# Layer norms that subtract the mean from the sums in PSUM, and a last chunk summed by its own product

## The chip, the cores and the metric

The kernel runs on one core of a Trainium2 chip. The metric is the time of one execution on the device, in microseconds. The kernel before took 3549.63 us, the median of three runs (3541.72 to 3550.85).

## The reference, cut to what matters

The program is a stack of four transformer layers over 512 tokens of 1024 features, in fp32. The first two (`hybrid_layer`) use RMS norms and are untouched. The last two are a gated delta rule layer and a differential attention layer, each followed by a mixture of experts; after each of these four parts stands a layer norm with a residual:

```python
ALPHA = (2 * DEPTH) ** 0.25
LN_EPS = 1e-5

def layer_norm(x, g, b):
    xf = x.astype(jnp.float32)
    mu = jnp.mean(xf, axis=-1, keepdims=True)
    var = jnp.mean(jnp.square(xf - mu), axis=-1, keepdims=True)
    return ((xf - mu) * lax.rsqrt(var + LN_EPS) * g + b).astype(x.dtype)

def second_block(x, ...):
    h = x
    for layer in range(DEPTH):
        ...
        h = layer_norm(ALPHA * h + mix, ln_mix_g[layer], ln_mix_b[layer])
        ffn = hierarchical_moe(h, moe_w_group[layer], moe_w_expert[layer], moe_w13[layer], moe_w2[layer])
        h = layer_norm(ALPHA * h + ffn, ln_ffn_g[layer], ln_ffn_b[layer])
    return h
```

`hierarchical_moe` picks two of 32 experts for each token and works through blocks of 128 rows, one expert each.

## The kernel before

The activations `x` stay in SBUF with features on the partitions: 8 chunks of 128 features by 512 tokens (`x[:, k, :]`, `KD` = 8). Each engine has a program of its own (`blk.tensor` is TensorE, `blk.scalar` ScalarE, `blk.vector` VectorE, `blk.gpsimd` GpSimd, `blk.sync` the queue that loads weights), written out in order; the order of the work is that of the code. The engines meet through counting semaphores (`pe_done`, `act_done`, `dve_done`, `slot_used`). `seq.step("l0.sum")` names a count that an instruction brings its engine to, and `seq.at("l0.sum")` is the count to wait for. A weight product is three passes over operands split in a high and a low part (L731 to L733); a product with the matrix of ones (`ones`) is one fp32 matmul, which the trace shows as two passes, and leaves the sum over 128 partitions in every partition.

There are four layer norms: `l0` and `l1` after the mixing parts, `m0` and `m1` after the experts. In each:

- VectorE forms the residual of chunk k, ALPHA * x + result, from a PSUM bank (`add_mix`, L2601, named `r{k}`).
- The sum over all 1024 features goes to PSUM bank 7. In l0 and l1 VectorE first adds the chunks up, one by one as they come (`add_up`, L2087, into `total2` or `total3`, all in `arena`), and one product with ones (L798, in `added_sums`) follows the last addition. In m0 and m1 the sum is collected by other products (L1283, L1288) while the experts' rows are turned back, and the last of them is L1288.
- ScalarE copies bank 7, scaled by 1/D (or ALPHA/D), to SBUF (`rs_`, L1664, named `mu`).
- VectorE subtracts it from each chunk (`centre`, L2352, named `c{k}`), ScalarE squares the chunk (L1668), and TensorE adds up the squares by one product with ones for each chunk (`column_sums`, L805).
- ScalarE turns the sum of squares into the inverse deviation (L1671, L1674), VectorE multiplies the chunks by it (L2368), and ScalarE applies gain and bias (L1680).

In l0 and l1 all eight subtractions come behind the last residual. In m0 and m1 VectorE does residual k and then the subtraction of chunk k - 2. `idle_products` (L766) are products whose result nobody reads; two stand behind the sum in l0 and l1, into bank 5. After l0 and l1 TensorE computes the router's logits with small products of 36 columns (L1171), 32 in the first four chunks and 32 in the last four, before the experts are chosen and their weights loaded.

Of the kernel before, what the change touches and what calls it, by code (L numbers as in the profile page):

```python
# [23 lines left out]
ALU = mybir.AluOpType  # L24
ACT = mybir.ActivationFunctionType
# [5 lines left out]
D = 1024  # L31
KD = D // P
# [11 lines left out]
ALPHA = (2 * LAYERS) ** 0.25  # L44
# [157 lines left out]
def build(nc, ins, out, old, new):  # L202
    ctx = ExitStack()
    with ctx:
        def sb(name, shape, dt=F32):
            return ctx.enter_context(nc.sbuf_tensor(name, shape, dt))

        def semaphore(name):
            return ctx.enter_context(nc.semaphore(name))


        pe_done, act_done, dve_done, pool_done = (semaphore(n) for n in ("pe_done", "act_done", "dve_done", "pool_done"))
# [21 lines left out]
        psum = ctx.enter_context(nc.psum_tensor("psum", [P, 8, 512], F32))  # L234

        const = sb("const", [P, CC_COLS])
        def cc(name):
            return const[:, CC[name][0]:CC[name][1]]
        ident, ones, perm = cc("ident"), cc("ones"), cc("perm")
        small = sb("small", [P, max(SM_COLS, S2_COLS)])  # L240
        scratch = sb("scratch", [P, 4, 8], I32)
        def s2(name):
            return small[:, S2[name][0]:S2[name][1]]
# [17 lines left out]
        x = sb("x", [P, KD, T])  # L261
# [114 lines left out]
        eg_b, rs2, total2 = tg_b[0], K0_b, M_b[0]  # L376
# [31 lines left out]
        total3 = pda[:, 0]  # L408
# [293 lines left out]
        def _(pe):  # L702
            seq = Sequence(pe, settled, old, new, "pe", "slot", "split_pe")
# [91 lines left out]
            def added_sums(stage, acc, bank=7, done="ss", pre="acc"):  # L795

                pe.wait_ge(dve_done, seq.at(f"{stage}.{pre}"))
                pe.matmul(psum[:, bank, :], ones, acc, start=True, stop=True) \  # L798
                    .then_inc(pe_done, seq.step(f"{stage}.{done}"))
# [13 lines left out]
            for l in range(LAYERS):  # L813
              with seq.layer(l):
# [14 lines left out]
                for kv in range(2):  # L829
                    pe.wait_ge(dve_done, seq.at(f"fm.d{9 + kv}"))  # L830
                    pe.wait_ge(dve_done, seq.at(f"cmp.b{kv}"))
                    for s in range(2):
                        w = slot().rearrange("p (l c) -> p l c", c=P)
                        for i in range(8):
# [3 lines left out]
                                           start=(two == 0), stop=(two == 15))  # L838
# [90 lines left out]
                for r in range(8):  # L929
# [4 lines left out]
                    for n in LAST_PAIR_LAST:  # L934
                        br, k = n // 4, n % 4
# [37 lines left out]

            def layer_norm_sums(stage, sq, acc=None, banks=(7, 6)):
                if acc is not None:
                    added_sums(stage, acc, banks[0], done="sum")
                    idle_products(2, 5)
                column_sums(stage, sq, banks[1])
                if stage == "m0":
                    idle_products(5, 5)  # L980
# [394 lines left out]
            done = 0  # L1375
# [24 lines left out]
        def _(act):  # L1400
            seq = Sequence(act, settled, old, new, "act", "dma_h0", "dma_h1", "dma_b0", "dma_b1", "dma_b2", "dma_b3", "cast", "stream_act")
# [66 lines left out]
            for l in range(LAYERS):  # L1468
              with seq.layer(l):
# [83 lines left out]
                for t in (3, 0, 1, 2):  # L1553
                    act.activation(values[:, :, t, :], psum[:, 4 + t, 0:3 * P].rearrange("p (b c) -> p b c", b=3), ACT.Copy,
                                   scale=token_rs[:, t:t + 1]).then_inc(act_done, seq.step())
# [104 lines left out]

            def layer_norm(stage, which, sq_, rs_, banks=(7, 6)):

                act.wait_ge(pe_done, seq.at(f"{stage}.sum"))
                act.activation(rs_, psum[:, banks[0], :], ACT.Copy, scale=(ALPHA if stage in ("m0", "m1") else 1.0) / D) \  # L1664
                    .then_inc(act_done, seq.step(f"{stage}.mu"))
                for k in range(KD):
                    act.wait_ge(dve_done, seq.at(f"{stage}.c{k}"))
                    act.activation(sq_[:, k, :], x[:, k, :], ACT.Square) \  # L1668
                        .then_inc(act_done, seq.step(f"{stage}.sq{k}"))
                act.wait_ge(pe_done, seq.at(f"{stage}.ss"))  # L1670
                act.activation(rs_, psum[:, banks[1], :], ACT.Ln, bias=cc("lneps"), scale=1.0 / D) \  # L1671
                    .then_inc(act_done, seq.step())
                act.wait_ge(act_done, seq.so_far())
                act.activation(rs_, rs_, ACT.Exp, scale=-0.5).then_inc(act_done, seq.step(f"{stage}.rs"))  # L1674
                for k in range(KD):
                    if k == 4 and stage in ROUTED:
                        act.wait_ge(pe_done, seq.at(f"{ROUTED[stage]}.rc"))
                        act.activation(s2("ab")[:, 0:NT + 36], psum[:, 5, 0:NT + 36], ACT.Copy)                             .then_inc(act_done, seq.step(f"{stage}.rc"))
                    act.wait_ge(dve_done, seq.at(f"{stage}.n{k}"))
                    act.activation(x[:, k, :], x[:, k, :], ACT.Identity, bias=norm_rows[:, 2 * which + 1, k:k + 1],  # L1680
                                   scale=norm_rows[:, 2 * which, k:k + 1]).then_inc(act_done, seq.step(f"{stage}.x{k}"))
                    if stage == "m0" and k:
                        da_high(k - 1)
                if stage == "m0":
                    da_high(KD - 1)
# [338 lines left out]
        def _(dve):  # L2024
            seq = Sequence(dve, settled, old, new, "dve", "split", "stream_dve")
# [55 lines left out]
            def add_up(acc, src, k, first=0):  # L2081

                if k == first + 1:
                    dve.tensor_tensor(acc, src(first), src(k), ALU.add).then_inc(dve_done, seq.step())
                elif k > first:
                    dve.wait_ge(dve_done, seq.so_far())
                    dve.tensor_tensor(acc, acc, src(k), ALU.add).then_inc(dve_done, seq.step())  # L2087
# [258 lines left out]

            def centre(stage, k, rs_):

                dve.wait_ge(act_done, seq.at(f"{stage}.mu"))
                if stage in ("m0", "m1"):  # L2350
                    dve.wait_ge(dve_done, seq.at(f"{stage}.r{k}"))
                dve.tensor_tensor(x[:, k, :], x[:, k, :], rs_, ALU.subtract) \  # L2352
                    .then_inc(dve_done, seq.step(f"{stage}.c{k}"))

            def layer_norm(stage, rs_):

# [256 lines left out]
            for r in range(8):  # L2613
                dve.wait_ge(slot_used, seq.at(f"wo.t{r}"))
                add_mix("l0", r, psum[:, WO_BANK[r % 4], :])
                if r in (2, 3):
                    fold_router(f"m{r - 2}", 2 * (r - 2))
                seq.note(f"wo.d{r}")
                if r < 8 - HIGHS:
                    split_weights(1)  # L2620
                if r:
                    dve.wait_ge(dve_done, seq.at(f"l0.r{r}"))
                add_up(total2, lambda k: x[:, k, :], r)
            seq.note("l0.acc")
            layer_norm("l0", rs2)

            def experts(m):
# [226 lines left out]
            for r in range(8):  # L2854
                dve.wait_ge(slot_used, seq.at(f"wo2.t{r}"))
                add_mix("l1", r, psum[:, r % 4, :])
                seq.note(f"wo2.d{r}")
                if r < 8 - HIGHS:
                    split_weights(1)
                if r:  # L2860
                    dve.wait_ge(dve_done, seq.at(f"l1.r{r}"))
                add_up(total3, lambda k: x[:, k, :], r)
            seq.note("l1.acc")
            layer_norm("l1", rs3)
            experts("m1")

# [160 lines left out]
```

## Time and profile before

| | |
|---|---|
| median of 3 runs | 3549.63 us (3541.72 to 3550.85) |
| the profiled execution, span | 3550.9 us, with no time listed around it |
| TensorE busy | 3408.3 us (96%) |
| VectorE busy | 2485.3 us (70%) |
| ScalarE busy | 1888.2 us (53%) |
| GpSimd busy | 379.1 us (11%) |
| share of the chain that ended last | TensorE 87%, VectorE 6%, ScalarE 3%, issue 2%, DMA 1% |

The busy shares are means over the whole span. The chain that ended last is followed back from the last instruction, at each step to what released it; its shares say which engine the time went by. The timeline lists instructions in order of time with their start and length. The granted clock is that of TensorE, 1.00 being 2.4 GHz.

### The profile page before, as it was taken

What the parts mean: (1) busy time and instruction counts of PE and PEld (TensorE: products, weight loads), DVE (VectorE), ACT (ScalarE), POOL (GpSimd) and SP (SyncE); (2) the same over time, 40 slices, a digit from 0 to 9 for tenths busy, and PEclk for the clock granted to TensorE, in tenths of its full rate; (3) what the DMA queues carried; (4) which work ended last, traced back from release to release, by engine and by line L of the source; (5) the groups of instructions that cost most, each with busy time, mean ns of one, the idle gap of its engine ahead of it and who ended that gap; (6) DMA issues with size and microseconds to landing.
All of it is one profiled execution on the core that took longest, in us unless ns stands there. A gap on an engine that the chain in (4) does not pass through costs nothing.

```text
span 3550.9 us, 50016 instructions
## 1 busy us (share of the span) xinstructions
PE 3408.3 (96%) x16710; PEld 2674.1 (75%) x16710; DVE 2485.3 (70%) x3707; ACT 1888.2 (53%) x2964; POOL 379.1 (11%) x371
## 2 busy tenths in 40 slices
PE   8999999999999999999989998999999999999997
PEld 6766788787766788787778876888888676778885
DVE  6676577727677577726656547999999556579996
ACT  5666422325566422324542335888888446268885
POOL 0010100001010100001034201111111000011110
PEclk9999999999999999999999998999999999899999
DMA  4211232232211222222200007999999321189995
GB/s 163 78 43 51 75 101 95 89 100 77 78 43 54 77 95 95 92 97 86 83 30 1 7 18 260 358 364 368 358 372 386 122 72 35 42 296 371 388 382 199
DMA packets 161082, 541.88 MB, mean 153 GB/s; under 512 B 28192, under 2 KB 28192, under 8 KB 160800
## 3 DMA queue, kind: packets, MB, share of 16 engines
q1 hardware_dynamic: 141408, 510.37, 40.0%
q0 software_dynamic: 16256, 16.84, 1.4%
q10 hardware_dynamic: 3264, 12.58, 0.9%
q8 instruction: 100, 1.64, 0.2%
q14 instruction: 54, 0.44, 0.0%
HBM read 547.02 MB, written 34.60 MB: 164 GB/s over the span
## 4 chain that ended last, share of the span: by engine, by line
PE 87%; DVE 6%; ACT 3%; issue 2%; DMA 1%; POOL 0%; ACTq 0%; SPq 0%; POOLq 0%; DVEq 0%
PE psum L731 24%; PE psum L733 23%; PE psum L732 23%; PE psum L1031 4%; PE psum L881 2%; PE psum L913 2%; PE psum L895 1%; PE psum L1222 1%; DVE arena L2063 1%; PE psum L805 1%; PE psum L1228 1%; DMA arena<-rows_out_m 1%; PE psum L1171 1%; DVE arena L2391 1%; ACT highs L1420 1%
## 5 line engine op out<-in xcount | busy, mean ns | idle before, releaser
L2742 DVE TENSOR_TENSOR ew_r<-arena,ehigh_r 128x1024 fp32r<-128x1024 f32 x648 | 750.5, 1219 | 25.6 <-ACT ehigh_r L1887 25.2
L1420 ACT ACTIVATE highs<-ring 128x1024 fp32r<-128x1024 f32 x292 | 308.4, 1057 | 683.7 <-PE psum L733 677.9
L1887 ACT ACTIVATE ehigh_r<-arena 128x1024 fp32r<-128x1024 f32 x648 | 632.3, 1053 | 37.1 <-DVE arena L2733 24.0
L2035 DVE TENSOR_TENSOR ring_rounded<-ring,highs 128x1024 fp32r<-128x1024 f32 x292 | 358.4, 1228 | 417.6 <-ACT highs L1420 417.5
L733 PE MATMUL psum<-oab_r,ring_rounded 128*128 128x512 f32 x1424 | 563.8, 396 | 0.0
L731 PE MATMUL psum<-oab_r,highs 128*128 128x512 f32 x1360 | 558.6, 411 | 5.1 <-DVE fm_r L2255 4.3
L732 PE MATMUL psum<-h_r,highs 128*128 128x512 f32 x1232 | 484.3, 393 | 0.0
L731 PE MATMUL psum<-ehigh_r,xT_high_r 128*128 128x512 f32 x864 | 352.9, 408 | 12.9 <-issue 6.6
L733 PE MATMUL psum<-ehigh_r,xT_low_r 128*128 128x512 f32 x864 | 341.2, 395 | 0.0
L732 PE MATMUL psum<-ew_r,xT_high_r 128*128 128x512 f32 x864 | 339.6, 393 | 0.0
L731 PEld LDWEIGHTS psum<-oab_r,highs 128*128 128x128 f32 x1360 | 256.2, 188 | 92.1 <-issue 33.4
L733 PEld LDWEIGHTS psum<-oab_r,ring_rounded 128*128 128x128 f32 x1424 | 268.8, 189 | 59.0
L732 PEld LDWEIGHTS psum<-h_r,highs 128*128 128x128 f32 x1232 | 232.1, 188 | 44.4 <-issue 1.0
L731 PEld LDWEIGHTS psum<-ehigh_r,xT_high_r 128*128 128x128 f32 x864 | 164.3, 190 | 45.9 <-issue 15.3
L733 PEld LDWEIGHTS psum<-ehigh_r,xT_low_r 128*128 128x128 f32 x864 | 163.9, 190 | 38.5
L732 PEld LDWEIGHTS psum<-ew_r,xT_high_r 128*128 128x128 f32 x864 | 164.6, 191 | 31.9
L731 PE MATMUL psum<-ehigh_r,hT_high_r 128*128 128x512 f32 x432 | 170.4, 394 | 4.4 <-DVE hT_low_r L2755 4.4
L1031 PE MATMUL psum<-arena 128*128 128x128 f32 x1216 | 156.4, 279 | 14.8 <-issue 5.1
L733 PE MATMUL psum<-ehigh_r,hT_low_r 128*128 128x512 f32 x432 | 169.3, 392 | 0.0
L1031 PEld LDWEIGHTS psum<-arena 128*128 128x128 f32 x1216 | 146.8, 193 | 28.9 <-issue 16.8
L732 PE MATMUL psum<-ew_r,hT_high_r 128*128 128x512 f32 x432 | 167.6, 388 | 0.0
L582 POOL TENSOR_TENSOR x<-x,arena 128x512 f32<-128x512 f32 x32 | 52.6, 1670 | 938.4 <-DVE arena L2063 938.4
(383 smaller groups left out, 6249.4 us busy)
## 6 DMA issues: line engine op xcount, KB each, us to landing
arena<-in_moe_w SPq DMA_DIRECT2D x648, 512.0 KB, 5.9
ring<-in_wstream SPq DMA_DIRECT2D x312, 512.0 KB, 3.4
arena<-rows_out_m ACTq DMA_DIRECT2D x8, 1024.0 KB, 8.1
rows_in_m<-arena ACTq DMA_DIRECT2D x4, 1024.0 KB, 4.0
x<-in_xT SPq DMA_DIRECT2D x8, 256.0 KB, 7.2
result<-x SPq DMA_DIRECT2D x8, 256.0 KB, 2.1
const<-in_const SPq DMA_DIRECT2D x1, 1112.5 KB, 9.6
arena<-rows_in_m,arena POOLq DMA_INDIRECT x58, 6.4
```

Source lines behind the costliest of these rows:

```text
L582: pool.tensor_tensor(x[:, k, :], x[:, k, :], src[:, k, :], ALU.add) \
L731: pe.matmul(acc, lhs[0], rhs[0], start=start, stop=False)
L732: pe.matmul(acc, lhs[0], rhs[1], start=False, stop=False)
L733: return pe.matmul(acc, lhs[1], rhs[0], start=False, stop=stop)
L805: mm = pe.matmul(psum[:, bank, :], ones, src[:, k, :], start=(i == 0), stop=(i == KD - 1))
L881: pe.matmul(psum[:, 2 * (p % 2) + g, 0:width(p)], q[:, qt * P:(qt + 1) * P], keys, start=True, stop=True).then_inc(pe_done, seq.step(f"h{p ...
L913: mm = pe.matmul(acc, values[:, KEYS[kind], kts[i], dims], ptbuf[:, u, i * P:(i + 1) * P], start=first and i == 0, stop=last and i == n - 1)
L1031: mm = pe.matmul(psum[:, bank, c], lhsT[:, c], rhs[:, c], start=True, stop=True)
L1420: act.activation(highs[:, r % HIGHS, :], ring[:, r, :], ACT.Copy) \
L1887: act.activation(ehigh_r[p], ew[:, p, :], ACT.Copy).then_inc(expert_cast[mi], 1)
L2035: dve.tensor_tensor(ring_r[:, c % R, :], ring[:, c % R, :], high.bitcast(F32), ALU.subtract).then_inc(weights_split, seq.step(ch="split"))
L2742: TT(ew_r[p], ew[:, p, :], ehigh_r[p].bitcast(F32), ALU.subtract).then_inc(expert_split[mi], 1)
```

## The change

Two edits. First, the sum over the features in l0 and l1: VectorE's running sum stops at chunk 6, and TensorE makes two products with ones into bank 7, one of the running sum and one of chunk 7 of `x`. Second, in all four layer norms ScalarE's scaled copy goes, and VectorE's subtraction becomes an instruction that reads the sum in PSUM, multiplies it by -1/D (or -ALPHA/D) and adds the chunk; it now waits for TensorE's sum and for its chunk's residual.

```diff
 def layer_norm_sums(stage, sq, acc=None, banks=(7, 6)):
     if acc is not None:
-        added_sums(stage, acc, banks[0], done="sum")
+        pe.wait_ge(dve_done, seq.at(f"{stage}.acc"))
+        pe.matmul(psum[:, banks[0], :], ones, acc, start=True, stop=False)
+        pe.wait_ge(dve_done, seq.at(f"{stage}.r{KD - 1}"))
+        pe.matmul(psum[:, banks[0], :], ones, x[:, KD - 1, :], start=False, stop=True) \
+            .then_inc(pe_done, seq.step(f"{stage}.sum"))
         idle_products(2, 5)
...
 def layer_norm(stage, which, sq_, rs_, banks=(7, 6)):        # ScalarE
-    act.wait_ge(pe_done, seq.at(f"{stage}.sum"))
-    act.activation(rs_, psum[:, banks[0], :], ACT.Copy, scale=(ALPHA if stage in ("m0", "m1") else 1.0) / D) \
-        .then_inc(act_done, seq.step(f"{stage}.mu"))
     for k in range(KD):
         act.wait_ge(dve_done, seq.at(f"{stage}.c{k}"))
...
 def centre(stage, k, rs_):                                   # VectorE
-    dve.wait_ge(act_done, seq.at(f"{stage}.mu"))
-    if stage in ("m0", "m1"):
-        dve.wait_ge(dve_done, seq.at(f"{stage}.r{k}"))
-    dve.tensor_tensor(x[:, k, :], x[:, k, :], rs_, ALU.subtract) \
-        .then_inc(dve_done, seq.step(f"{stage}.c{k}"))
+    dve.wait_ge(pe_done, seq.at(f"{stage}.sum"))
+    dve.wait_ge(dve_done, seq.at(f"{stage}.r{k}"))
+    dve.scalar_tensor_tensor(x[:, k, :], psum[:, 7, :], -(ALPHA if stage in ("m0", "m1") else 1.0) / D,
+                             x[:, k, :], ALU.mult, ALU.add).then_inc(dve_done, seq.step(f"{stage}.c{k}"))
...
-                if r:
+                if 0 < r < KD - 1:
                     dve.wait_ge(dve_done, seq.at(f"l0.r{r}"))
-                add_up(total2, lambda k: x[:, k, :], r)
-            seq.note("l0.acc")
+                if r < KD - 1:
+                    add_up(total2, lambda k: x[:, k, :], r)
+                    seq.note("l0.acc")
             layer_norm("l0", rs2)
```

The last hunk stands once more for l1, with `total3` and `l1`.

TensorE at the end of l0's last output tile: the last weight product, the sum over the features, the idle products, the column sums of the squares and the router's first product. `arena` holds the running sum and, in the column sums, the squares. Before:

```order
L733 MATMUL psum<-zo_high_74,ring_rounded 128x512
L798 MATMUL psum<-arena,const 128x512 [waits dve_done]
L766 MATMUL psum<-const 128x512 x2
L805 MATMUL psum<-arena,const 128x512 [waits act_done] x8
L1171 MATMUL psum<-small,x 128x36 [waits dve_done]
```

And now:

```order
L733 MATMUL psum<-zo_high_74,ring_rounded 128x512
L977 MATMUL psum<-arena,const 128x512 [waits dve_done]
L979 MATMUL psum<-x,const 128x512 [waits dve_done]
L766 MATMUL psum<-const 128x512 x2
L805 MATMUL psum<-arena,const 128x512 [waits act_done] x8
L1175 MATMUL psum<-small,x 128x36 [waits dve_done]
```

One product became two, each with a wait for VectorE: the first for the running sum, the second for the last residual.

VectorE at the same place: the last two residuals, the additions into the running sum, the eight subtractions and the first multiplication by the inverse deviation, before:

```order
L2601 SCALAR_TENSOR_TENSOR x<-x,psum 128x512 [waits slot_used]
L2087 TENSOR_TENSOR arena<-arena,x 128x512 [waits dve_done]
L2601 SCALAR_TENSOR_TENSOR x<-x,psum 128x512 [waits slot_used]
L2087 TENSOR_TENSOR arena<-arena,x 128x512 [waits dve_done]
L2352 TENSOR_TENSOR x<-x,arena 128x512 [waits act_done] x8
L2368 TENSOR_TENSOR x<-x,arena 128x512 [waits pe_done,dve_done,act_done]
```

And now:

```order
L2601 SCALAR_TENSOR_TENSOR x<-x,psum 128x512 [waits slot_used]
L2088 TENSOR_TENSOR arena<-arena,x 128x512 [waits dve_done]
L2601 SCALAR_TENSOR_TENSOR x<-x,psum 128x512 [waits slot_used]
L2352 SCALAR_TENSOR_TENSOR x<-psum,x 128x512 [waits dve_done,pe_done] x8
L2368 TENSOR_TENSOR x<-x,arena 128x512 [waits pe_done,dve_done,act_done]
```

The last addition is gone, and the subtractions follow the residual and wait for TensorE instead of ScalarE.

VectorE in m0, where residuals and subtractions alternate, before:

```order
L2601 SCALAR_TENSOR_TENSOR x<-x,psum 128x512 [waits pe_done]
L2777 TENSOR_SCALAR arena<-const,arena 128x128 [waits act_done]
L2601 SCALAR_TENSOR_TENSOR x<-x,psum 128x512 [waits pe_done] x2
L2352 TENSOR_TENSOR x<-x,arena 128x512 [waits dve_done,act_done]
L2601 SCALAR_TENSOR_TENSOR x<-x,psum 128x512 [waits pe_done]
```

And now:

```order
L2601 SCALAR_TENSOR_TENSOR x<-x,psum 128x512 [waits pe_done]
L2778 TENSOR_SCALAR arena<-const,arena 128x128 [waits act_done]
L2601 SCALAR_TENSOR_TENSOR x<-x,psum 128x512 [waits pe_done] x2
L2352 SCALAR_TENSOR_TENSOR x<-psum,x 128x512 [waits dve_done,pe_done]
L2601 SCALAR_TENSOR_TENSOR x<-x,psum 128x512 [waits pe_done]
```

Nothing changes its place in m0 and m1; the subtraction has another form and waits for TensorE.

## Rows read from the trace of the kernel before

**Rows 1.** The page: span, and the engines' shares of the chain that ended last.

```profile
span 3550.9 us, 50016 instructions
...
PE 87%; DVE 6%; ACT 3%; issue 2%; DMA 1%; POOL 0%; ACTq 0%; SPq 0%; POOLq 0%; DVEq 0%
```

**Rows 2.** The chain in order of time: start, length, engine, tile, line.

```profile
2113.66 7.13 PE psum L805 x16
```

**Rows 3.** The timeline of l0: start, length, engine, line, operation, out<-in, count.

```profile
2104.14 0.69 DVE L2087 TENSOR_TENSOR arena<-arena,x 128x512 f32<-128x512 f32 x1
...
2108.25 0.39 PE L732 MATMUL psum<-zo_low,highs 128*128 128x512 f32 x1
...
2108.48 0.40 PE L733 MATMUL psum<-zo_high,ring_rounded 128*128 128x512 f32 x1
2108.92 0.69 DVE L2601 SCALAR_TENSOR_TENSOR x<-x,psum 128x512 f32<-128x512 f32 x1 [4.08 <-PE psum L733]
2109.71 0.69 DVE L2087 TENSOR_TENSOR arena<-arena,x 128x512 f32<-128x512 f32 x1
...
2110.46 1.12 PE L798 MATMUL psum<-arena,const 128*128 128x512 f32 x2 [1.58 <-DVE arena L2087]
...
2111.62 0.60 ACT L1664 ACTIVATE arena<-psum 128x512 f32<-128x512 f32 x1 [11.40 <-PE psum L798]
...
2112.25 4.90 DVE L2352 TENSOR_TENSOR x<-x,arena 128x512 f32<-128x512 f32 x8 [1.85 <-ACT arena L1664]
...
2112.97 4.84 ACT L1668 ACTIVATE arena<-x 128x512 f32<-128x512 f32 x8 [0.76 <-DVE x L2352]
...
2113.66 7.13 PE L805 MATMUL psum<-arena,const 128*128 128x512 f32 x16 [0.36 <-ACT arena L1668]
```

**Rows 4.** The timeline of l1, VectorE.

```profile
3062.98 0.69 DVE L2601 SCALAR_TENSOR_TENSOR x<-x,psum 128x512 f32<-128x512 f32 x1 [4.04 <-PE psum L733]
...
3066.31 4.90 DVE L2352 TENSOR_TENSOR x<-x,arena 128x512 f32<-128x512 f32 x8 [1.85 <-ACT arena L1664]
```

**Rows 5.** The timeline of m0.

```profile
2785.03 1.28 DVE L2601 SCALAR_TENSOR_TENSOR x<-x,psum 128x512 f32<-128x512 f32 x2
...
2786.31 0.60 ACT L1664 ACTIVATE arena<-psum 128x512 f32<-128x512 f32 x1 [1.52 <-PE psum L1288]
2786.94 0.69 DVE L2352 TENSOR_TENSOR x<-x,arena 128x512 f32<-128x512 f32 x1 [0.63 <-ACT arena L1664]
```

**Rows 6.** The timeline of m1.

```profile
3528.88 1.28 DVE L2601 SCALAR_TENSOR_TENSOR x<-x,psum 128x512 f32<-128x512 f32 x2
...
3529.61 0.60 ACT L1664 ACTIVATE arena<-psum 128x512 f32<-128x512 f32 x1 [0.96 <-PE psum L1288]
3530.24 0.69 DVE L2352 TENSOR_TENSOR x<-x,arena 128x512 f32<-128x512 f32 x1
...
3531.44 0.68 DVE L2352 TENSOR_TENSOR x<-x,arena 128x512 f32<-128x512 f32 x1
```

**Rows 7.** VectorE's forms that read PSUM: by line (ns, min/median/max), then the timeline.

```profile
L2601 DVE SCALAR_TENSOR_TENSOR x<-x,psum x32: 677/686/690, 2069.2 to 3535.6; 128x512 f32<-128x512 f32 x32
...
L2063 DVE SCALAR_TENSOR_TENSOR arena<-psum,small,arena x14: 737/740/751, 811.1 to 1618.5; 128x512 f32<-128x512 f32 x14
...
811.05 2.73 DVE L2063 SCALAR_TENSOR_TENSOR arena<-psum,small,arena 128x512 f32<-128x512 f32 x4 [4.62 <-ACT arena L1463]
```

**Rows 8.** L1171 in l0; then stretches, where the granted clock stands third from the end.

```profile
2120.63 3.66 PE L1171 MATMUL psum<-small,x 128*128 128x36 f32 x32
...
2125.41 7.00 PE L1171 MATMUL psum<-small,x 128*128 128x36 f32 x32
...
2120.00:2124.00 4.00, 4.00 (x33) 3.56 (x32) 1.79 (x3) 2.38 (x4) 0.00 (x0) 1.00 0.00 0
...
2128.00:2132.00 4.00, 4.00 (x20) 4.00 (x21) 1.41 (x3) 2.15 (x3) 0.00 (x0) 0.50 0.00 0
3532.00:3536.00 4.00, 4.00 (x6) 1.51 (x6) 4.00 (x8) 2.13 (x4) 0.00 (x0) 0.60 0.00 0
```

More of the change, by code:

```diff
@@ L2859, in _ @@
                     split_weights(1)
-                if r:
+                if 0 < r < KD - 1:
                     dve.wait_ge(dve_done, seq.at(f"l1.r{r}"))
-                add_up(total3, lambda k: x[:, k, :], r)
-            seq.note("l1.acc")
+                if r < KD - 1:
+                    add_up(total3, lambda k: x[:, k, :], r)
+                    seq.note("l1.acc")
             layer_norm("l1", rs3)
```

## The prediction

> **What bounds the kernel now.** I read the page first: its engine chain. TensorE holds 87% of the chain that ended last and VectorE and ScalarE 9% together, over a span of 3550.9 us [rows 1]. The change touches neither the weight products nor the experts, only the four layer norms, so the second view is that chain in order of time: there the column sums of the squares in a layer norm stand on it, 7.13 us of TensorE in l0 [rows 2]. A layer norm is thus a place where nothing else runs, and what is cut from its serial steps should come off the whole. The third view is the timeline, stage by stage, since each norm has its own limit.
>
> In l0 [rows 3] the steps are a strict ladder. The last output tile's last pass starts at 2108.48; the last residual (L2601) runs from 2108.92 to 2109.61; the last addition into the running sum (L2087) from 2109.71 to 2110.40; the product with ones (L798) from 2110.46 to 2111.58, before which TensorE stood 1.58 us; the scaling copy to SBUF on ScalarE (L1664) starts at 2111.62; the first subtraction of the mean (L2352) at 2112.25; the first square (L1668) at 2112.97; the first column sum (L805) at 2113.66. l1 repeats it: from the start of the last residual to the first subtraction it takes 3066.31 - 3062.98 = 3.33 us, and in l0 2112.25 - 2108.92 = 3.33 us too [rows 3, 4].
>
> In m0 and m1 VectorE alternates residuals and subtractions, and only the first subtraction waits for the mean. In m0 two residuals start at 2785.03 and end at 2786.31, ScalarE's copy starts at 2786.31, and the subtraction at 2786.94 [rows 5]. In m1 the residuals end at 3530.16, the copy had started at 3529.61 already, and the subtraction starts at 3530.24 [rows 6]: the mean was nearly in time there.
>
> **The change part by part.**
>
> The running sum's last addition goes, once in l0 and once in l1. On the ladder it occupies from the start of the last residual plus 0.79 us (2109.71 - 2108.92) to its own end, and all behind it comes 2109.71 - 2108.92 = 0.79 us earlier, since the residual now releases TensorE directly. In exchange TensorE runs two products instead of one. The first needs the sum of chunks 0 to 6, whose last addition started at 2104.14 and took 0.69 us, so it was ready 4 us before TensorE gets there [rows 3]. It can start one spacing behind the last pass: 2108.25 to 2108.48 is 0.23 us in a run of these passes, so 2108.71; a product with ones is two passes, and a pass costs (7.13 - 1.12)/14 = 0.43 us, from L805's sixteen and L798's two. Two passes end their issue at 2108.71 + 0.86 = 2109.57. The second product waits for the residual (ends 2109.61, plus the 0.06 us that L798 took after its release) and starts at 2109.67. So the added product lies wholly beside VectorE's last residual, with 0.10 us to spare; without that cover it would cost 0.86 us. Sum ready at 2109.67 + 1.12 = 2110.79.
>
> ScalarE's scaled copy goes, four times. In l0 the subtraction then starts at 2110.79 plus the 0.04 us after a release (2108.92 against 2108.48 + 0.40), so 2110.83 against 2112.25: 1.42 us, which is the addition's 0.79 and the copy's 2112.25 - 2111.62 = 0.63. What is late next: the two idle products (L766) behind the sum. They now issue from 2109.67 + 0.86 = 2110.53 to 2112.25, and the first square is ready at 2113.66 - 1.42 = 2112.24. It is a tie, so I book 1.41 us. From there TensorE paces the sums (16 passes in 7.13 us, 0.43 each, 0.86 a chunk) while VectorE delivers a chunk each (4.90 - 0.69)/7 = 0.60 us, and all that follows moves with it. l1 has the same distances: 1.41 us again.
>
> In m0 the new subtraction starts when the sum is ready. ScalarE took it at 2786.31, and the residual before lets VectorE go at 2785.03 + 2 x 0.60 = 2786.23; so 2786.31 against 2786.94, 0.63 us. In m1 the sum is there at 3529.61, and VectorE is free at 3528.88 + 1.20 = 3530.08 against 3530.24: 0.16 us [rows 5, 6]. ScalarE's own 0.60 us a copy is worth nothing more, because it waits for VectorE's chunks afterwards.
>
> The 32 subtractions change their form: from two SBUF inputs to PSUM first, a constant, and SBUF second. Before has no such form with a constant. One neighbour is the residual, with x first and PSUM second: median 686 ns, and 1.28 us for two, a spacing of 0.59 to 0.60 [rows 6, 7]. The other has PSUM first and a scalar from SBUF: median 740 ns, and 2.73 us for four, so (2.73 - 0.74)/3 = 0.66 us [rows 7]. The subtraction now takes 0.60 us. I take 0.60, as the residual has the constant and the same three tensors. Nothing of this length goes faster than 0.60 in these rows, so a gain is excluded. The dear end is 0.06 us an instruction. In m0 and m1 the first six of the eight subtractions are on the path (a residual and a subtraction alternate in 1.20 us, 3530.24 to 3531.44 [rows 6], slower than TensorE's 0.86 a chunk; the last three come at 0.60, and TensorE queues); in l0 and l1 only the first. That makes 14 and 0.9 us at most.
>
> The Trainium skill, page VectorE: DVE Perf Modes, section on the TRN2 errata, has a rule against this change: a VectorE instruction that reads PSUM pays a fixed 120 cycles where one from SBUF pays 58, and its section Rules for kernel authors advises a copy to SBUF first where many operations read the result, which is what the removed copy did. By it, as an estimate, 62 cycles at its 0.96 GHz are 65 ns, 14 of them 0.9 us, and the gain would be 2.7 us. The trace disagrees on the residual (686 ns with PSUM, and 0.60 us spacing) and would agree on the 740 ns form.
>
> **Sum.** 1.41 + 1.41 + 0.63 + 0.16 = 3.6 us; with the dear form 2.7 us. The profiled execution has a span of 3550.9 us, and no time is listed around it; it is as slow as the slowest of the three runs (3550.85), so the sum gives 3547.3 for a repeat of it. Against the median of the runs, 3549.63, it is 3546.0, which I predict. The three runs lie 9 us apart, over twice the sum. 0.3% is 10.6 us, about what a measurement of this kernel can tell from no change: 3539.0 and 3560.3 are the bounds of the three chances.
>
> **The clock.** After the sums come 32 small products of L1171 in 3.66 us while the granted clock is 1.00 (2.4 GHz), and the next 32 take 7.00 us at 0.50 (1.2 GHz) [rows 8]. So where the clock falls is worth 3.3 us a stage, as much as the whole sum. Before it fell in l0 TensorE had had the 1.58 us stop, the idle and column sums, and a lot of small products. The change takes the stop down to about 0.1 us and leaves the rest. I book nothing, in either direction.
>
> **The rivals.**
>
> A. The clock stays up. If the shorter stop keeps 2.4 GHz through the second lot of L1171 in l0 and l1, each gains 7.00 - 3.66 = 3.3 us on top: 3.6 + 6.7 = 10.3 us, 3539.3. For it: that the stop is gone. Against: it lies 15 us ahead of the fall, and small products stand right before it.
>
> B. The subtractions are dear, as the page has it or as L2063 shows: 2.7 us, 3546.9. Only beyond 0.26 us more each, a spacing of 0.86, would 14 of them eat the gain; no row of PSUM reads is near that.
>
> C. It does not arrive. The norms come earlier, but the clock falls earlier too, and the small products, which TensorE bounds, lose what was won: 3549.6. For it: the same number of small passes follows a shorter stretch of sums. Against: l0 has a whole lot of them at full clock with time to spare.
>
> D. The other side: the clock falls into the column sums. Place: L805 in l0 and l1, 7.13 us at 1.00. At half clock they take 14.3, 7.1 us more in each, so 14.3 - 3.6 = 10.7 us slower, 3560.3. It decides from the point where a quarter of the passes, 4 of 16 in each stage, run at 0.50 (a quarter of 7.1 us, twice, is 3.6). For it: m1's sums had a mean clock of 0.60 in 3532 to 3536 [rows 8]. Against: both l norms ran theirs at 1.00 after a longer stop than they will have now.
>
> **How the numbers follow.** My forecast, 3.6 us, has 0.50; B 0.17; C 0.15; A 0.12; D 0.06. All but A and D lie within 0.3%. A is at the bound, and the spread of runs can carry some of the forecast over it: faster 0.13. Of D's 0.06 most is a partial fall: slower 0.04. Same 0.83. The range holds forecast, B and C with the runs' spread around them, and reaches towards A: 3538 to 3553. For the forecast alone it would be 3541 to 3550.
>
> **What would show it.** The subtraction row in l0 should start 1.9 us after the last residual's start (3.33 - 1.42) and in l1 as well; TensorE's first product of the pair should start 0.23 us after the last pass, with next to no stop between the pair; the subtractions should be 686 ns with 4.90 us for eight (740 ns and 5.4 us speak for B); in m0 the first subtraction follows the residuals by 0.0 to 0.1 us, without ScalarE. The sums should still be 7.13 us. The forecast is wrong if L1171's two lots no longer take 3.7 and 7.0 us (A, C, D), or if the norms get shorter by this much and the time between the first norm and the end does not.

## The result, and the profile after

The changed kernel took 3535.27 us, the median of seven runs (3533.31 to 3542.66), beside 3544.33 us for seven runs of the kernel before. The ratio is 0.9975, with a 95% interval of 0.9965 to 0.9985: 9 us faster, somewhere from 5 to 12. The forecast was 3.6 us and 3546.0, in a range that ended at 3538. The sign was right, the size was not, and the time fell below the range.

The page of the profile after differs little from that of [rows 1]:

```profile
span 3540.8 us, 50032 instructions
PE 3404.3 (96%) x16714; PEld 2670.5 (75%) x16714; DVE 2484.0 (70%) x3705; ACT 1886.8 (53%) x2960; POOL 381.2 (11%) x371
...
PE 87%; DVE 6%; ACT 3%; issue 2%; DMA 1%; POOL 0%; ACTq 0%; SPq 0%; POOLq 0%; DVEq 0%
```

The ladder of l0, to be laid beside [rows 3], in the timeline of the kernel after (start, length, engine, line, operation, out<-in, count, idle time before):

```profile
2103.35 0.39 PE L733 MATMUL psum<-zo_high,ring_rounded 128*128 128x512 f32 x1
2103.58 1.02 PE L977 MATMUL psum<-arena,const 128*128 128x512 f32 x2
2103.78 0.69 DVE L2601 SCALAR_TENSOR_TENSOR x<-x,psum 128x512 f32<-128x512 f32 x1 [4.07 <-PE psum L733]
2104.52 1.12 PE L979 MATMUL psum<-x,const 128*128 128x512 f32 x2
2105.48 1.88 PE L766 MATMUL psum<-const 128*128 128x512 f32 x4
2105.68 4.87 DVE L2352 SCALAR_TENSOR_TENSOR x<-psum,x 128x512 f32<-128x512 f32 x8 [1.22 <-PE psum L979]
2106.41 4.81 ACT L1669 ACTIVATE arena<-x 128x512 f32<-128x512 f32 x8 [11.32 <-DVE x L2352]
2107.20 7.03 PE L805 MATMUL psum<-arena,const 128*128 128x512 f32 x16
...
2114.26 0.69 ACT L1672 ACTIVATE arena<-psum,const 128x512 f32<-128x512 f32 x1 [3.05 <-PE psum L805]
```

Count from the start of the last residual (L2601): the first subtraction comes after 1.90 us instead of 3.33, the first column sum after 3.42 instead of 4.74, ScalarE's logarithm after 10.48 instead of 11.91. The product of the running sum (L977) starts 0.23 us behind the last weight pass, and no idle time stands before L979. In l1 the distances are the same to 0.02 us. The subtraction's line, over all four norms (ns, min/median/max):

```profile
L2352 DVE SCALAR_TENSOR_TENSOR x<-psum,x x32: 677/678/691, 2105.7 to 3527.4; 128x512 f32<-128x512 f32 x32
```

So in l0 and l1 the serial steps did what the prediction said, and nearly to the hundredth; only the first column sum is 0.1 us behind its step, which is regained by the logarithm. What it did not say is where the rest of the 9 us is. First, what is no effect of the change: the two profiles already differ by 2108.92 - 2103.78 = 5.1 us when l0's last residual starts, in layers whose instructions are the same. One place is around 690 us, where TensorE ran at a mean granted clock of 0.66 in the one and 1.00 in the other (stretches with busy time of PE, PEld, DVE, ACT, POOL, then the granted clock, DMA share and GB/s). Before:

```profile
690.00:700.00 10.00, 7.46 (x20) 5.90 (x21) 4.83 (x7) 2.48 (x4) 0.00 (x0) 0.66 0.16 52
```

After:

```profile
690.00:700.00 10.00, 8.44 (x37) 6.92 (x38) 5.30 (x7) 3.10 (x5) 0.00 (x0) 1.00 0.32 98
```

A pair of profiles can thus not be subtracted from end to end. It has to be read in stretches between two steps of the same work, and over several executions. This is what the experiments were laid out for: each gives a profile and 10 to 12 timed runs, beside 34 or 35 timed runs of the kernel before on the same chip.

### The profile page after: what moved, and what is told of

It is laid out like the page before. It is cut to its first block, busy times and chain, and to the rows that moved or that the text cites. A ratio compares the mean times of both kernels' runs of the same rounds, so it can differ in the third digit from the quotient of the medians.

```text
span 3540.8 us, 50032 instructions
## 1 busy us (share of the span) xinstructions
PE 3404.3 (96%) x16714; PEld 2670.5 (75%) x16714; DVE 2484.0 (70%) x3705; ACT 1886.8 (53%) x2960; POOL 381.2 (11%) x371
## 4 chain that ended last, share of the span: by engine, by line
PE 87%; DVE 6%; ACT 3%; issue 2%; DMA 1%; POOL 0%; ACTq 0%; SPq 0%; POOLq 0%; DVEq 0%
PE psum L731 24%; PE psum L733 23%; PE psum L732 23%; PE psum L1035 4%; PE psum L881 2%; PE psum L913 2%; PE psum L895 1%; PE psum L1226 1%; DVE arena L2064 1%; PE psum L1232 1%; DVE arena L2391 1%; DMA arena<-rows_out_m 1%; PE psum L1175 1%; PE psum L1325 1%; PE psum L805 1%
## 5 line engine op out<-in xcount | busy, mean ns | idle before, releaser
L731 PE MATMUL psum<-ehigh_r,xT_high_r 128*128 128x512 f32 x864 | 352.1, 408 | 10.2 <-DVE xT_low_r L2747 6.3
L1035 PE MATMUL psum<-arena 128*128 128x128 f32 x1216 | 156.6, 280 | 14.8 <-issue 5.1
```

The costliest lines, as they stand in the source:

```text
L731: pe.matmul(acc, lhs[0], rhs[0], start=start, stop=False)
L1035: mm = pe.matmul(psum[:, bank, c], lhsT[:, c], rhs[:, c], start=True, stop=True)
```

## The experiments

Three explanations stood against each other. *Ladder alone*: the change is worth its serial steps, and the rest is the luck of seven runs. *Stop*: TensorE's 1.58 us stop before the sum brought the clock down in the router's products, and its end gives the clock back. *Timing*: whatever shortens the norm shortens the time at the lower clock behind it. Every "give or take" below is a 95% interval.

**The kernel before, again.**

> The kernel before, unchanged, timed against itself. Every theory: ratio 1.000 and a difference of medians under 3 us. A larger difference says how much of the 9 us may be chance. Its profile, beside that of the kernel before already shown, tells how far two executions of one program differ in the two RMS-norm layers, where the pair shown differed by 5.3 us with equal code.

Ratio 0.9999 (0.9991 to 1.0008): no difference, as it should be. The runs of this kernel lie 14 to 15 us apart in each set of 34 or 35, and seven runs of each kernel leave an interval of over 3 us on either side. The two profiles of this one program differ by 0.9 us when l0's last residual starts.

**One edit at a time.** `e2_sum_only` keeps ScalarE's copy and the old subtraction:

```diff
-    added_sums(stage, acc, banks[0], done="sum")
+    pe.wait_ge(dve_done, seq.at(f"{stage}.acc"))
+    pe.matmul(psum[:, banks[0], :], ones, acc, start=True, stop=False)
+    pe.wait_ge(dve_done, seq.at(f"{stage}.r{KD - 1}"))
+    pe.matmul(psum[:, banks[0], :], ones, x[:, KD - 1, :], start=False, stop=True) \
+        .then_inc(pe_done, seq.step(f"{stage}.sum"))
```

> Only the first edit: the running sum stops at chunk 6 and TensorE makes two products; ScalarE's scaled copy stays. Ladder alone: 0.79 us in l0 and in l1, 1.6 us faster. Clock theory (TensorE's 1.58 us stop before the sum is what brings the clock down in the router's products, and this edit is the one that removes it): 1.6 plus the 5 us that the sum leaves unexplained, about 6.5 us faster. Untouched-stage theory (the rest comes from stages whose instructions did not change): no telling by this edit, 1.6 to 6.

Ratio 0.9995 (0.9986 to 1.0003), 1.6 us faster by the means of all runs, give or take 1.6. `e3_psum_only` is the changed kernel with this hunk, and the last addition on VectorE, put back.

> Only the second edit: the subtraction reads the sum in PSUM and ScalarE's copy goes; the running sum still takes all eight chunks on VectorE, so TensorE still stops 1.58 us before the sum. Ladder alone: 0.63 + 0.63 + 0.63 + 0.16 = 2.0 us faster. Clock theory: 2.0 us too, nothing more, since the stop stays. If instead this one has 6 us or more, the unexplained part hangs on the second edit.

Ratio 0.9997 (0.9988 to 1.0006), 0.8 us faster, give or take 2.0. In the profiles the first subtraction starts 2.53 us after the last residual's start with the first edit alone and 2.70 with the second, against 3.33: 0.80 and 0.63 us, as the ladder has it. The 6.5 us that the stop theory wanted of the first edit did not come. The two edits one at a time give 2.4 us together, give or take 2.5, and both at once 4.3, give or take 2.9, on this chip: that the two are worth more together than their sum is not shown.

**The changed kernel, again, on two chips.**

> The changed kernel once more. Ladder alone: 3.6 us faster than before. Clock theory: about 9 us again, the two edits adding up (6.5 + 2). Chance: anything between, and then the first measurement was at the end of its interval. In the profile the norms' steps should be those of the first (first subtraction 1.91 us after the last residual's start).

Ratio 0.9988 (0.9978 to 0.9999).

> The changed kernel on the same chip as the three others, for the comparison: 4 to 9 us faster than before by the two measurements so far; 2.8 on the ladder in l0 and l1, 0.3 in m0 and m1, the rest the clock's share.

Ratio 0.9979 (0.9971 to 0.9988). Over the three measurements the changed kernel has 30 runs with a mean of 3539.2 us, and the kernel before 111 with 3546.1: 6.8 us faster, give or take 1.6. So the first 9 us were partly luck, and still the ladder's 3 us are not the whole.

**The stop filled, in the kernel before.**

```diff
 if acc is not None:
+    idle_products(1, 5)
     added_sums(stage, acc, banks[0], done="sum")
```

> The kernel before with one more idle product (two passes, 0.86 us) in l0 and l1 ahead of the sum, inside TensorE's 1.58 us stop. The ladder cannot move: the sum still waits for VectorE. Stop theory (the stop is what brings the clock down in the router's products): the clock stretch at 1.2 GHz in l1 gets shorter than the 17.1 us of both profiles of before, and from the last residual of l1 to its first expert product it takes 57 to 58.5 us instead of 60.3; 2 to 4 us faster in all. Rival, timing alone (the low stretch gets shorter because the norm's steps lie earlier relative to it, whatever fills them): 60.3 us there and no change in all.

Ratio 1.0007 (0.9996 to 1.0018). The idle time before the sum fell from 1.58 to 0.71 us in l1 (timeline):

```profile
3052.88 1.02 PE L766 MATMUL psum<-const 128*128 128x512 f32 x2
...
3054.61 1.13 PE L798 MATMUL psum<-arena,const 128*128 128x512 f32 x2 [0.71 <-DVE arena L2088]
```

and in l1 from the last residual to the first expert product it took 60.5 us as before, where the stop theory asked for 57 to 58.5. The runs were 0.9 us slower, give or take 3.3, which leaves little of the 2 to 4 us gain that this theory wanted. In l0 of this profile the router's products ended 1.2 us earlier than in the three other profiles with the old norm; that is one execution, and it leans towards the stop theory. Against it speaks `e3_psum_only`: it kept the 1.58 us stop, and its clock fell as late behind the last residual as in the changed kernel (16.6 us in l0, 16.1 in l1, see below).

**The stop back, in the changed kernel.** The product of the running sum is left out, so the mean in l0 and l1 is taken from chunk 7 alone.

```diff
 pe.wait_ge(dve_done, seq.at(f"{stage}.acc"))
-pe.matmul(psum[:, banks[0], :], ones, acc, start=True, stop=False)
 pe.wait_ge(dve_done, seq.at(f"{stage}.r{KD - 1}"))
-pe.matmul(psum[:, banks[0], :], ones, x[:, KD - 1, :], start=False, stop=True) \
+pe.matmul(psum[:, banks[0], :], ones, x[:, KD - 1, :], start=True, stop=True) \
```

> The changed kernel without the product of the running sum in l0 and l1, so that the mean there is taken from chunk 7 alone (that part of the computation is left out). The ladder stays that of the changed kernel, since this product lay beside VectorE's residual: first subtraction 1.91 us after the last residual's start. TensorE stops about 0.9 us there again. Stop theory: part of the clock's gain is lost, 57 us or more from the last residual of l1 to its first expert product, against 55.1 and 55.6 in the two profiles of the changed kernel. Timing alone: 55.1 to 55.6 again and the time of the changed kernel. If the first subtraction is later or earlier than 1.91, the added product was not hidden.

Ratio 0.9976 (0.9966 to 0.9985), 8.4 us faster than before, give or take 2.6, and so no slower than the changed kernel. TensorE stood 0.87 us before the remaining product:

```profile
2109.46 1.10 PE L978 MATMUL psum<-x,const 128*128 128x512 f32 x2 [0.87 <-DVE x L2600]
...
2110.59 3.08 DVE L2351 SCALAR_TENSOR_TENSOR x<-psum,x 128x512 f32<-128x512 f32 x5 [1.28 <-PE psum L978]
```

The first subtraction comes 1.97 us after the last residual's start, against 1.91 with the product: the added product is hidden, as predicted. From l1's last residual to its first expert product it took 56.4 us, below the 57 that the stop theory asked for and above the 55.1 to 55.6 of the timing theory; so by this number both theories missed. By the timed runs, and by the clock's fall (16.6 us after the last residual in l0 and 16.1 in l1, as in e4), the end of such a stop is not what the gain comes from.

**By norms.** `g3_l_norms_only` has the old copy and subtraction in m0 and m1, `g4_m_norms_only` has them in l0 and l1, with the old sum there. VectorE's side (ScalarE's copy is put back in the same norms):

```diff
 def centre(stage, k, rs_):
+    if stage not in ("l0", "l1"):          # g4: ("m0", "m1")
+        dve.wait_ge(act_done, seq.at(f"{stage}.mu"))
+        dve.wait_ge(dve_done, seq.at(f"{stage}.r{k}"))
+        dve.tensor_tensor(x[:, k, :], x[:, k, :], rs_, ALU.subtract) \
+            .then_inc(dve_done, seq.step(f"{stage}.c{k}"))
+        return
```

> The changed kernel with the copy and the old subtraction put back in m0 and m1. Ladder: m0 and m1 are worth 0.2 each by the profiles taken so far, so 2.8 us faster than before on the ladder, and with the clock's share in l0 and l1 about 5, like the changed kernel within 0.5 us. If the prediction's 0.63 us for m0 holds, 0.8 us less than the changed kernel; no measurement of the whole time tells these apart, the profile's m0 does: 2.27 us from its first residual to its first subtraction at full clock, 2.8 if the clock is low there.

> The kernel before with only m0 and m1 changed. Ladder: 0.3 us (0.8 by the prediction), no change that can be measured. A gain of 2 us or more would say that the unexplained part lies in m0 and m1. Profile: first subtraction 2.1 us after the first residual in both, residuals and subtractions alternating in 1.20 us; l1 as in the kernel before, 60.3 us from its last residual to its first expert product.

Ratios 0.9983 (0.9974 to 0.9992) and 0.9997 (0.9988 to 1.0006): 7.2 us faster, give or take 2.3, and 1.3, give or take 2.3. The gain is in l0 and l1. From m0's first residual to its first subtraction it takes 2.10 us in g4; with the old form it took 2.27 in the kernel before run again and in e2, 2.42 in g3, and 2.82 in the first profile and in g1. In m1 it is 2.14 in g4 against 2.27. So m1 is worth 0.1 us, and m0 0.2 to 0.7, by execution. One number missed: g4, whose l1 is that of the kernel before, took 58.6 us there instead of 60.3, so this stretch is not the same in every execution of one program.

**Does it pay to shorten the norm further, or to lengthen it?** Three variants of the changed kernel. In `h1_pair_of_squares` VectorE adds the last two squares and TensorE makes seven column sums:

```diff
+    dve.wait_ge(act_done, seq.at(f"{stage}.sq{KD - 1}"))
+    dve.tensor_tensor(squares[:, KD - 2, :], squares[:, KD - 2, :], squares[:, KD - 1, :], ALU.add) \
+        .then_inc(dve_done, seq.step(f"{stage}.pair"))
```

> The changed kernel, and in l0 and l1 VectorE, idle after its eight subtractions, adds the last two squares, so that TensorE makes seven column sums instead of eight. Ladder: the added pair is ready 8.2 us after the last residual's start (last square 6.81, its 0.63 us, the addition's 0.69), before TensorE has done the first six (3.42 + 6 x 0.86 = 8.6), so the seventh ends 0.86 us earlier than the eighth did: ScalarE's logarithm starts 9.6 us after the last residual's start instead of 10.5. 1.7 us faster than the changed kernel on the ladder; with timing alone as the cause of the clock's share, 2 to 3.5. If VectorE's addition is late instead, the logarithm stays at 10.5 or later.

The logarithm came at 9.63 us, as expected, in both norms. In l0's timeline of this kernel VectorE's addition (L2368) is over 0.4 us before TensorE's last sum begins:

```profile
2107.81 0.69 DVE L2368 TENSOR_TENSOR arena<-arena 128x512 f32<-128x512 f32 x1 [0.69 <-ACT arena L1677]
2108.90 1.02 PE L987 MATMUL psum<-arena,const 128*128 128x512 f32 x2
```

And the kernel was not faster than the changed one: 0.9988 (0.9980 to 0.9997) beside 0.9979 on the same chip, 2.9 us slower by the means, give or take 2.7. Its profile shows what became of l0's 0.86 us: the stretch from the first to the last multiplication by the inverse deviation took 10.30 us instead of 8.96, since in this execution the clock fell 14.1 us after the last residual and not 16.6. No version here beats the changed kernel.

`h2_third_idle_product` has `idle_products(3, 5)` behind the sum instead of two, `h3_no_idle_products` has none.

> The changed kernel with three idle products behind the sum in l0 and l1 instead of two. The prediction booked a tie between the idle products and the first square; if it holds, the column sums start a whole product, 0.86 us, later (4.2 to 4.3 us after the last residual's start instead of 3.42), 1.7 us slower than the changed kernel. Timing alone as the cause of the clock's share: more than that is lost, 3 us or more, as in the kernels with one edit. A product that costs nothing would say that TensorE had room.

> The changed kernel without the two idle products behind the sum in l0 and l1. The first square still comes at 3.3 to 3.4 us, so the ladder stays and TensorE stops 1.7 us between the sum and the column sums. If such stops decide the clock, the low stretch starts in the column sums or earlier in the router's products and this is 3 us or more slower than the changed kernel; if the place in time alone decides, no change against the changed kernel, 54.8 to 57.5 us (l0) and 55.1 to 56.4 us (l1) from the last residual to the first expert product.

h2: 0.9992 (0.9983 to 1.0000). The column sums started 4.28 us after the last residual, so the third product is paid in full and the tie was real; the kernel lost 4.1 us of the changed kernel's gain by the means, give or take 2.7, of which the ladder explains 1.7. h3: 0.9981 (0.9972 to 0.9989). TensorE stopped 1.4 us between the sum and the column sums, and the kernel was 2.4 us slower than the changed one by the means, give or take 2.7: no harm is shown, and the 3 us that were asked about are not excluded. Its profile missed the expected range in l1, 56.8 us from the last residual to the first expert product instead of 55.1 to 56.4; in l0 it was inside (55.3).

## Why the prediction was wrong

**Where the clock's share lies.** The router's small products (L1171, L1175 after) begin in front of the stretch from the first to the last multiplication by the inverse deviation (L2368) and end with it, because each multiplication waits for its chunk's products. This stretch has the same work in every kernel. Four of its rows, with the granted clock third from the end, from the kernel before run again (l1, then l0):

```profile
3075.20:3086.70 11.50, 11.43 (x61) 11.20 (x60) 4.69 (x8) 5.68 (x8) 0.00 (x0) 0.57 0.01 1
2121.30:2131.60 10.30, 10.25 (x61) 10.05 (x60) 4.69 (x8) 5.45 (x8) 0.00 (x0) 0.66 0.00 0
```

and from the changed kernel run again (l1, then l0):

```profile
3064.90:3074.20 9.30, 9.30 (x61) 9.10 (x60) 4.67 (x7) 5.45 (x8) 0.00 (x0) 0.73 0.01 2
2115.50:2124.30 8.80, 8.79 (x61) 8.59 (x60) 4.64 (x7) 5.45 (x8) 0.00 (x0) 0.77 0.00 0
```

Length times clock is 11.5 x 0.57 = 6.6, 10.3 x 0.66 = 6.8, 9.3 x 0.73 = 6.8 and 8.8 x 0.77 = 6.8 us. TensorE is busy throughout, the work is constant, and to within 3% the length is set by the clock alone. The first profile of the changed kernel fits too, and shows that chance has a hand in it (l0, 11.7 x 0.56 = 6.6):

```profile
2115.70:2127.40 11.70, 11.70 (x61) 11.47 (x60) 4.62 (x7) 5.68 (x8) 0.00 (x0) 0.56 0.00 0
```

There the ladder's 1.4 us were lost again, before the experts began: 23.7 us from the last residual to the last multiplication, against 23.5 in the kernel before.

**Where the clock falls.** In l0 it fell 16.5 to 16.7 us after the start of the last residual in eleven of the fourteen profiles, whatever had been done to the norm. In the kernel before run again the last residual started at 2108.04:

```profile
2123.60:2124.60 1.00, 1.00 (x10) 0.98 (x9) 0.54 (x1) 1.00 (x2) 0.00 (x0) 1.00 0.00 0
2124.60:2125.60 1.00, 1.00 (x7) 1.00 (x6) 0.00 (x0) 0.47 (x2) 0.00 (x0) 0.50 0.00 0
```

and in the changed kernel run again at 2103.59:

```profile
2119.20:2120.20 1.00, 1.00 (x11) 1.00 (x10) 0.41 (x1) 0.01 (x1) 0.00 (x0) 1.00 0.00 0
2120.30:2121.30 1.00, 1.00 (x7) 1.00 (x7) 0.56 (x2) 0.78 (x1) 0.00 (x0) 0.50 0.00 0
```

The fall keeps its place behind the last residual while the ladder brings the router's products forward, so more of them run at 2.4 GHz. The eleven profiles show it in steps. With the first multiplication 13.29 us after the last residual (before, e1, g4) the stretch took 10.24 to 10.29 us; at 12.73 (h2) 9.72; at 12.67 (e3) 9.66; at 12.50 (e2) 9.42; at 11.87 to 11.93 (e4, h4, g2, g3, h3) 8.87 to 9.05. A microsecond won ahead of the products comes back nearly twice by the last multiplication. The three others are the changed kernel's first profile, where the clock fell after 13.3 us, h1 (14.1) and g1 (17.9, and a stretch of 9.02 us). In l1 the fall came after 14.8 to 15.2 us in seven profiles, 16.1 in five and 16.9 in two. At about 15 us the last multiplication stood 24.8 to 25.0 us behind the last residual with the old norm (before, e1, g1), 23.3 with one edit (e2) and 22.1 with both (the first profile, h3): 2.7 us for the ladder's 1.4.

**The account, over several profiles.** Means in us over the four profiles whose l0 and l1 are those of the kernel before (the first, e1, g1, g4), and the five with both edits there (the first of the changed kernel, e4, h4, g2, g3); every length is the difference of two starts in the timeline.

| stretch | l0 without | l0 with | l1 without | l1 with |
|---|---|---|---|---|
| last residual to first multiplication | 13.29 | 11.88 | 13.29 | 11.88 |
| first to last multiplication | 9.95 | 9.51 | 11.15 | 9.54 |
| to the first expert product | 34.07 | 34.02 | 35.47 | 34.18 |
| to the next norm's first residual | 617.0 | 616.1 | 404.6 | 403.7 |

The first line is the ladder: 1.41 us each. Below it, in l1, another 1.6 us lie in the router's products and 1.3 in the routing behind them, and about 0.9 in the experts of either. In l0 the mean hides 0.9 us of the clock's share: of the four profiles without the edits one had a late fall (g1), of the five with them one an early one. In all l0 gives 2.8 us and l1 5.2, m0 0.4 and m1 0.1 by the means: 8.5 us from a few executions, against the 6.8 (give or take 1.6) of the timed runs. In l1's single profiles the stretch from last residual to first expert product was 60.3, 60.3, 60.5 and 58.6 us without the edits, 57.4 and 58.0 with one of them, 55.6, 55.1, 55.3, 56.4 and 55.8 with both.

**Point by point.**

- *The last addition and the copy in l0 and l1, 1.41 us each*: right. 1.42 us at the first subtraction, 1.41 at the first multiplication.
- *The added product is hidden, with 0.10 us to spare*: right. It starts 0.23 us behind the last pass, and without it the subtraction comes no earlier (1.97 us against 1.91).
- *The tie with the idle products*: right, by h2, where a third one delayed the logarithm by 11.35 - 10.49 = 0.86 us. Without the two (h3) the column sums start 3.31 us after the last residual instead of 3.42, and the logarithm no earlier. The sixteen passes took 7.03 us, not 7.13, for this reason.
- *The dear subtraction (rival B)*: did not come. 678 ns and 4.87 us for eight, a spacing of (4.87 - 0.68)/7 = 0.60; the 740 ns form was no guide. The rule of the Trainium skill (VectorE: DVE Perf Modes, the section on the TRN2 errata) would, as an estimate, have asked for 65 ns more than the old form's 682 with both inputs in SBUF; the measurement differs from it, and decides here. The advice of the Trainium skill (the same page, section Rules for kernel authors), a copy to SBUF first where many operations are to come, did not pay with eight readers on VectorE: without the copy the first subtraction came 0.63 us earlier (e3).
- *m0's 0.63 us*: right for the execution that it was read from, and taken for a constant of the kernel. There, and in g1, the granted clock was 0.50 from the first residual to the first subtraction and the old form took 2.82 us; the new form at the same clock took 2.13 (h3), 0.69 less. In the kernel before run again the clock was up 0.3 us after the first residual, and it took 2.27 against 2.11 in the changed kernel: 0.16. Over five profiles with the old form and nine with the new the means are 2.52 and 2.16, and m1's 2.27 and 2.13. The ladder is 1.41 + 1.41 + 0.36 + 0.14 = 3.3 us.
- *The clock, for which nothing was booked*: this is the step that failed. The prediction saw that the clock decides 3.3 us a stage and left its two directions to rivals A and C, priced at all or nothing. What came is a part of A: not the clock kept up through the second lot, but a fall that stays where it was while the products move ahead of it, which returns another 1.3 us or so in each stage by the last multiplication. With what lies behind the products, 3.3 us of ladder became the 6.8 of the timed runs. A's reason, the stop, is not borne out (e3, g1, g2). C's, that the clock falls earlier too, came only in l0 of the changed kernel's first profile.
- *The base*: 3549.63 us, the median of three runs, was a slow draw. 111 runs of the same kernel have a mean of 3546.1, 3.5 us less. And the measured 3535.27 was a fast draw: 30 runs of the changed kernel have a mean of 3539.2, 3.9 us more. Of the 10.7 us between forecast and measured time these two pieces of luck are 7.4, and the effect itself, 6.8 us instead of 3.6, is 3.2. The profiled execution was not as slow as the slowest of the three, but slower: a span is 1.8 us below its run's time (3540.8 and 3542.66 for the changed kernel), so as an estimate its own time was 3552.7.
- *The range*: it knew a spread of runs of 9 us and left 8 us below the forecast. The base and the effect's size, both in one direction, took 6.7 of them, and the fast draw of the seven runs the rest and 2.7 more. The mean of 30 runs lies inside it.

**What stays open.** That the router's products gain by running further ahead of the fall is shown, in both stages and at several lengths of the ladder. What the fall itself hangs on is not: it kept its place in most profiles of l0 and had three in l1. The 1.3 us in l1's routing behind the products go with less time at the lower level (14.8 to 15.2 us of it there without the edits, 8.4 to 10.2 with both), but why this time ends earlier is not shown. The low time ended 4.4 to 7.4 us after the products in all profiles, so that an earlier end of the products may also end it earlier; this is argued only. The 0.9 us in the experts of either stage have no cause shown. h2, whose column sums begin 0.86 us later, kept l1's gain but for this 0.86 us (56.2 us to the first expert product) and lost 2.1 us in l0; h1, 0.86 us earlier, won nothing more. Chance from one execution to the next is as large as these effects.

## What to carry to other kernels

A chain of small serial steps is worth cutting by its own ladder, which a timeline gives to the hundredth: take the addition that gates a product into the product, and let the consumer read PSUM itself when its spacing there is that of SBUF. Where TensorE-bound work follows at a clock that falls, do not book that clock at zero. See first behind which step it falls: where the fall stays put and the work moves ahead of it, each microsecond won ahead counts nearly twice at that place. Price both directions and widen the range, since 3 us of ladder became 7. And take the base and every term that hangs on the clock from more than one execution; a wait that appears in one profile may be that execution's own, as m0's late sum shows.

## What the runs showed of the hardware

- A VectorE instruction of 128x512 fp32 with PSUM as its first input, a constant and an SBUF second input takes 678 ns and follows itself every 0.60 us, like one with two SBUF inputs (682 ns, 0.60).
- TensorE's router stretch keeps length times granted clock at 6.6 to 6.8 us from 0.56 to 0.77, in l0 and l1 and in both kernels.
- The clock fell from 2.4 to 1.2 GHz 16.5 to 16.7 us after the start of l0's last residual in eleven of fourteen profiles, while the products that run there began 10.3 to 11.7 us after it.
- In one program the granted clock in stages without any change differed between executions (0.66 and 1.00 around 690 us), and the time to the same instruction by up to 8.6 us: l0's last residual started between 2100.3 and 2108.9 us over fourteen profiles, in all of which the instructions up to l0's last weight product are the same.
